# Issuing the two head halves of an RWKV-7 mixer one after the other instead of alternating them

## The edit

Three things are reordered; the products and their operands stay. The scores' matmuls, and VectorE's evictions of them, go through all blocks of the first half before the second. The third, fourth and sixth solve product are looped by half first, and within the fourth and sixth the product with the state `s1` (64 rows) follows directly on the products with 128 rows that it is added to. The score semaphores are numbered accordingly.

```diff
--- before.py
+++ after.py
@@ -237,7 +237,7 @@
         def score_no(l, g, hh, part):
 
 
-            return (l * G + g) * 6 + 2 * part + hh
+            return (l * G + g) * 6 + 3 * hh + part
 
 
 
@@ -974,20 +974,18 @@
                 def scores(g):
 
                     r = g % 2
-                    for c in range(2):
-                        for hh in range(2):
-                            p = 2 * hh + c
-                            dve.wait_ge(s["score_mm"], score_no(l, g, hh, c) + 1)
+                    for hh in range(2):
+                        for p in (2 * hh, 2 * hh + 1):
+                            dve.wait_ge(s["score_mm"], score_no(l, g, hh, p % 2) + 1)
                             TTop(sc[:, r, p].rearrange("p (b n) -> p b n", b=2),
                                  bank[p][:].rearrange("p (b n) -> p b n", b=2),
                                  up_mask[:].rearrange("p z n -> p (z n)").unsqueeze(1).to_broadcast(
                                      [P, 2, 2 * P]), ALU.mult).then_inc(s["score_taken"], 1)
-                    for hh in range(2):
                         dve.wait_ge(s["score_mm"], score_no(l, g, hh, 2) + 1)
-                        TTop(dd[:, r, 2 * hh:2 * hh + 2],
-                             bank[4 + hh][:, 0:2 * P].rearrange("p (c n) -> p c n", c=2),
-                             level1[:].unsqueeze(1).to_broadcast([P, 2, P]), ALU.mult
-                             ).then_inc(s["score_taken"], 1)
+                        last = TTop(dd[:, r, 2 * hh:2 * hh + 2],
+                                    bank[4 + hh][:, 0:2 * P].rearrange("p (c n) -> p c n", c=2),
+                                    level1[:].unsqueeze(1).to_broadcast([P, 2, P]), ALU.mult
+                                    ).then_inc(s["score_taken"], 1)
                     dve.wait_ge(s["score_taken"], score_no(l, g, 1, 2) + 1)
                     link(TTop(dT[:, r], sc[:, r, :, 0:P], levelT[:, 0:1].to_broadcast([P, 4, P]), ALU.mult))
                     ident4 = ident[:].unsqueeze(1).to_broadcast([P, 4, P])
@@ -1396,29 +1394,26 @@
                     def free(n):
 
                         if g % 2:
-                            pe.wait_ge(s["score_taken"], score_no(l, g - 1, 0, 0) + n + 1)
+                            pe.wait_ge(s["score_taken"], score_no(l, g - 1, 0, n) + 1)
 
                     if g == 2:
                         pe.wait_ge(s["yT_act"], 2 * l + 1)
                         pe.wait_ge(s["yT_dve"], 2 * l + 1)
-                    halves = [(hh, slice(hh * HD, (hh + 1) * HD)) for hh in range(2)]
-                    for c in range(2):
-                        tok = slice(c * P, (c + 1) * P)
-                        for hh, ch in halves:
-                            free(2 * c + hh)
-                            mm(bank[2 * hh + c][:, 0:2 * P], icl[ch, g, tok], zr[ch, g, c], start=True, stop=True)
-                        for hh, ch in halves:
-                            mm(bank[2 * hh + c][:, 2 * P:4 * P], rkv[ch, 4 + g, tok], zr[ch, g, c], start=True,
+                    for hh in range(2):
+                        ch = slice(hh * HD, (hh + 1) * HD)
+                        for c in range(2):
+                            tok = slice(c * P, (c + 1) * P)
+                            p = 2 * hh + c
+                            free(3 * hh + c)
+                            mm(bank[p][:, 0:2 * P], icl[ch, g, tok], zr[ch, g, c], start=True, stop=True)
+                            mm(bank[p][:, 2 * P:4 * P], rkv[ch, 4 + g, tok], zr[ch, g, c], start=True,
                                stop=True).then_inc(s["score_mm"], 1)
-                    for c in range(2):
-                        tok = slice(c * P, (c + 1) * P)
-                        for hh, ch in halves:
-                            if c == 0:
-                                free(4 + hh)
+                        free(3 * hh + 2)
+                        for c in range(2):
+                            tok = slice(c * P, (c + 1) * P)
                             last = mm(bank[4 + hh][:, tok], zr[ch, g, c, 0], icl[ch, g, tok], start=True,
                                       stop=True)
-                            if c == 1:
-                                last.then_inc(s["score_mm"], 1)
+                        last.then_inc(s["score_mm"], 1)
 
                 def sb_scores(hd):
 
@@ -1526,26 +1521,24 @@
                     if pair == 0:
                         sb_z(SOLVE_SLOTS[0])
                     pe.wait_ge(s["solve_act"], 4 * base + 2)
-                    halves = [(hh, slice(hh * HD, (hh + 1) * HD)) for hh in range(2)]
-                    for r in range(2):
-                        for hh, ch in halves:
-                            mm(bank[2 + hh][ch, r * HD:(r + 1) * HD], bktok[:, 0, vcol(r, hh)],
-                               usb[:, 0, 2 * r + hh], start=True, stop=False)
-                        for hh, ch in halves:
-                            last = mm(bank[2 + hh][ch, r * HD:(r + 1) * HD], bktok[:, 1, vcol(r, hh)],
-                                      vtok[:, 0, vcol(r, hh)], start=False, stop=True)
+                    for hh in range(2):
+                        ch = slice(hh * HD, (hh + 1) * HD)
+                        for r in range(2):
+                            o = bank[2 + hh][ch, r * HD:(r + 1) * HD]
+                            mm(o, bktok[:, 0, vcol(r, hh)], usb[:, 0, 2 * r + hh], start=True, stop=False)
+                            last = mm(o, bktok[:, 1, vcol(r, hh)], vtok[:, 0, vcol(r, hh)], start=False,
+                                      stop=True)
                     last.then_inc(s["solve_mm"], 1)
                     if pair == 0:
                         sb_arg(SOLVE_SLOTS[0] - 1)
                     pe.wait_ge(s["solve_dve"], base + 1)
                     for hh in range(2):
+                        ch = slice(hh * HD, (hh + 1) * HD)
                         for r in range(2):
-                            mm(bank[4 + hh][:, r * HD:(r + 1) * HD], sc[:, r, 2 * hh + 1, 2 * P:3 * P],
-                               vtok[:, 1, vcol(r, hh)], start=r == 0, stop=False, skip_group_check=True)
-                    for r in range(2):
-                        for hh, ch in halves:
-                            last = mm(bank[4 + hh][:, r * HD:(r + 1) * HD], zr[ch, 2 * pair + r, 1, 0],
-                                      s1[ch, r], start=False, stop=True, skip_group_check=True)
+                            o = bank[4 + hh][:, r * HD:(r + 1) * HD]
+                            mm(o, sc[:, r, 2 * hh + 1, 2 * P:3 * P], vtok[:, 1, vcol(r, hh)], start=True,
+                               stop=False)
+                            last = mm(o, zr[ch, 2 * pair + r, 1, 0], s1[ch, r], start=False, stop=True)
                     last.then_inc(s["solve_mm"], 1)
                     if pair == 0:
                         sb_o(SOLVE_SLOTS[1] - 2)
@@ -1557,20 +1550,18 @@
                     if pair == 0:
                         sb_z(SOLVE_SLOTS[1])
                     pe.wait_ge(s["solve_act"], 4 * base + 4)
-                    out = lambda hh, ch, r, c: bank[1 + hh][ch, (2 * r + c) * P:(2 * r + c + 1) * P]
-                    for r in range(2):
-                        for c in range(2):
-                            for hh, ch in halves:
-                                mm(out(hh, ch, r, c), usb[:, c, 2 * r + hh], sc[:, r, 2 * hh + c, P:2 * P],
-                                   start=r + c == 0, stop=False, skip_group_check=True)
-                            for hh, ch in halves:
-                                mm(out(hh, ch, r, c), vtok[:, c, vcol(r, hh)],
-                                   sc[:, r, 2 * hh + c, 3 * P:4 * P], start=False, stop=c == 0,
-                                   skip_group_check=True)
-                    for r in range(2):
-                        for hh, ch in halves:
-                            last = mm(out(hh, ch, r, 1), s1[ch, r], zr[ch, 2 * pair + r, 1, 1], start=False,
-                                      stop=True, skip_group_check=True)
+                    for hh in range(2):
+                        ch = slice(hh * HD, (hh + 1) * HD)
+                        for r in range(2):
+                            for c in range(2):
+                                o = bank[1 + hh][ch, (2 * r + c) * P:(2 * r + c + 1) * P]
+                                p = 2 * hh + c
+                                mm(o, usb[:, c, 2 * r + hh], sc[:, r, p, P:2 * P], start=True, stop=False)
+                                last = mm(o, vtok[:, c, vcol(r, hh)], sc[:, r, p, 3 * P:4 * P],
+                                          start=False, stop=c == 0)
+                                if c:
+                                    last = mm(o, s1[ch, r], zr[ch, 2 * pair + r, 1, 1], start=False,
+                                              stop=True)
                     last.then_inc(s["solve_mm"], 1)
                     if pair == 0:
                         sb_arg(SOLVE_SLOTS[1] - 1)
```

## The program it belongs to

```
def step(S, inp):                       # one token, all heads
    r_t, w_t, k_t, v_t, z_t, b_t = inp
    Sz = jnp.einsum('bhvk,bhk->bhv', S, z_t)
    S = S * w_t[:, :, None, :] + Sz[..., None] * b_t[:, :, None, :] + v_t[..., None] * k_t[:, :, None, :]
    return S, jnp.einsum('bhvk,bhk->bhv', S, r_t)
```

## Baseline

| | |
|---|---|
| time, median of 3 | 1966.7 us (1964.91 to 1967.05) |
| the profiled execution | 1967.05 us, span 1965.3 us |
| mean granted TensorE clock | 0.964 |
| busy: PE, DVE, ACT, POOL | 1852.5, 1253.7, 1000.6, 94.5 us |
| chain that ended last: PE, DVE, ACT | 88%, 6%, 3% |

### One profiled run, no edit

How to read it: one execution, slowest core, us unless ns; L and a number is a source line. 1 busy time by engine, 2 the same in 40 slices (tenths; PEclk the granted TensorE clock), 3 DMA queues, 4 the chain that set the end, 5 groups by cost and what they waited for, 6 DMA issues and landing times.

```text
span 1965.3 us, 23895 instructions
## 1 busy us (share of the span) xinstructions
PE 1852.5 (94%) x8892; PEld 1480.4 (75%) x8892; DVE 1253.7 (64%) x1298; ACT 1000.6 (51%) x1094; POOL 94.5 (5%) x125
## 2 busy tenths in 40 slices
PE   6989897999979989896999999999999999999997
PEld 5868765888868778755887887878878788788785
DVE  1244435544431453426888878888888788888886
ACT  1313225343332322224776767767767677676765
POOL 3012200000000120300000000000000000000000
PEclk9989988999989997986999999999999999999998
DMA  4420007555514300006999999999999999999994
GB/s 169 141 87 1 1 1 239 192 178 192 178 34 137 114 34 1 1 28 218 353 367 311 365 356 317 367 312 360 367 308 365 334 339 367 306 366 356 318 365 166
DMA packets 321404, 442.77 MB, mean 225 GB/s; under 512 B 6804, under 2 KB 271121, under 8 KB 321361
## 3 DMA queue, kind: packets, MB, share of 16 engines
q1 hardware_dynamic: 320196, 438.76, 65.8%
q0 software_dynamic: 1040, 3.38, 0.5%
q10 hardware_dynamic: 124, 0.03, 0.0%
HBM read 441.09 MB, written 1.05 MB: 225 GB/s over the span
## 4 chain that ended last, share of the span: by engine, by line
PE 88%; DVE 6%; ACT 3%; DMA 1%; issue 1%; POOL 0%; SPq 0%; ACTq 0%; DVEq 0%; POOLq 0%
PE bank L1616 13%; PE bank L1618 13%; PE bank L1617 13%; PE bank L1312 7%; PE bank L1640 7%; PE bank L1638 7%; PE bank L1639 7%; PE bank L1582 3%; PE bank L1499 2%; PE bank L1497 2%; PE bank L1713 2%; PE bank L1624 2%; PE bank L1366 1%; PE bank L1750 1%; DVE sc L981 1%; PE bank L1486 1%
## 5 line engine op out<-in xcount | busy, mean ns | idle before, releaser
L1100 DVE TENSOR_TENSOR gu_lo<-raw_gu,gu_hi 128x2048 fp32r<-128x2048 f32 x256 | 574.3, 2284 | 10.1 <-ACT gu_hi L824 9.1
L1616 PE MATMUL bank<-gu_hi,xT_hi 128*128 128x512 f32 x1128 | 450.2, 399 | 6.7 <-DVE xT_lo L905 4.5
L1617 PE MATMUL bank<-gu_lo,xT_hi 128*128 128x512 f32 x1128 | 446.3, 396 | 0.0
L824 ACT CAST gu_hi<-raw_gu 128x2048 fp32r<-128x2048 f32 x224 | 416.4, 1909 | 8.7 <-DMA raw_gu<-in_moe_up 8.7
L1105 DVE TENSOR_TENSOR d_lo<-raw_d,d_hi 128x2048 fp32r<-128x2048 f32 x127 | 291.0, 2291 | 132.2 <-ACT d_hi L830 112.3
L1618 PE MATMUL bank<-gu_hi,xg_lo 128*128 128x512 f32 x904 | 357.9, 396 | 0.0
L830 ACT CAST d_hi<-raw_d 128x2048 fp32r<-128x2048 f32 x112 | 213.8, 1909 | 218.1 <-PE bank L1640 218.1
L1616 PEld LDWEIGHTS bank<-gu_hi,xT_hi 128*128 128x128 f32 x1128 | 212.3, 188 | 59.3 <-DVE xT_lo L905 4.9
L1617 PEld LDWEIGHTS bank<-gu_lo,xT_hi 128*128 128x128 f32 x1128 | 212.3, 188 | 52.4 <-issue 1.7
L1638 PE MATMUL bank<-d_hi,hT_hi 128*128 128x512 f32 x560 | 232.3, 415 | 1.7 <-DVE d_lo L1105 1.7
L1640 PE MATMUL bank<-d_hi,hT_lo 128*128 128x512 f32 x560 | 221.5, 396 | 0.0
(11 more groups left out here) (310 smaller groups left out, 1940.0 us busy)
## 6 DMA issues: line engine op xcount, KB each, us to landing
raw_gu<-in_moe_gate SPq DMA_DIRECT2D x114, 1024.0 KB, 6.2
raw_gu<-in_moe_up SPq DMA_DIRECT2D x114, 1024.0 KB, 8.8
raw_d<-in_moe_down SPq DMA_DIRECT2D x113, 1024.0 KB, 7.7
raw_gu<-in_w_in SPq DMA_DIRECT2D x12, 2048.0 KB, 8.1
raw_gu<-in_ff_gate SPq DMA_DIRECT2D x14, 1024.0 KB, 5.1
raw_gu<-in_ff_up SPq DMA_DIRECT2D x14, 1024.0 KB, 7.6
raw_d<-in_ff_down SPq DMA_DIRECT2D x14, 1024.0 KB, 5.0
raw_gu<-in_w_out SPq DMA_DIRECT2D x4, 2048.0 KB, 8.4
```

The lines of the kernel that those rows point to most:

```text
L824: nc.scalar.copy(gu_hi[:, v, k], raw_gu[:, v, k]).then_inc(moe.gu_hi, 1)
L1100: TTop(gu_lo[:, slot, k], raw_gu[:, slot, k], gu_hi[:, slot, k].bitcast(F32), ALU.subtract).then_inc(q.gu_lo, 1)
L1616: mm(bank[v][:], hi, gu_hi[:, slot, k], start=k == 0, stop=False)
L1617: mm(bank[v][:], hi, gu_lo[:, slot, k], start=False, stop=False)
```

## A guess before measuring

The prediction took the recurrent mixers' dependent chain across TensorE, VectorE and ScalarE, not DMA, as the bound. Scores +3 us, four solves about +25 us, less 5 us of clock, gave +23 us: 1989 us, range 1977 to 2000 us.

## Timing with the edit

The kernel now needs 1.2% more time.

The changed kernel took 1991.9 us (median of 4, 1990.65 to 1996.13) against 1966.9 us before (median of 4): 1.0115 times as long, 95% interval 1.0088 to 1.0142, or +25.0 us.

What follows compares the result with a forecast made beforehand.

Steps and rivals of the forecast that it cites:

- largest step: Solves of both layers: head halves issued one after the other lose side-by-side running, 1.7 us plus about 1.3 us per solve.
- the lost side-by-side running of the halves: Recurrent mixer: alternating head halves run side by side; one after the other, each such pair was expected to cost twice as much.
- the changes of row height: Solves: some 12 more switches between 128-row and 64-row matmuls add 2.4 us per head pair at full clock.
- The eight rounds of 128-row products: Solves, per head pair: eight rounds of 0.21 us gain 1.7 us when the halves no longer alternate.
- The state product (the third) and the closing 64-row products of the fourth and sixth: Solves, per head pair: the state product and the two closing products gain about 1.3 us from issuing halves in turn.
- The price of a change of height: TensorE in the solves: two records cost 0.42 us with a switch instead of 0.22 us without.
- two slow solves: Second solve of each layer, at half clock before: the change costs more there, say 7 us until the clock rises.
- The way to a faster kernel that was weighed: Fuller TensorE holds full clock through merges and solves: about 1961 us; chance of faster by over 0.2%: 0.03.
- Its 15 us from the slow solves: Part of the faster case: slow solves at full clock return 15 us, besides about 11 us from the merges.
- The scores: Scores in both mixers: reordering mostly hidden behind VectorE's 2.46 us of masks; about +0.8 us, four times, +3 us.
- The 5 us that were to come back through the clock: First merges after the scores, at 0.55 clock: busier TensorE ahead may shorten the slow part; 5 us taken off.

## Afterwards

### Why the time was right and its largest step wrong

The time was forecast as 1989 us, slower by about 22 us through TensorE's solves; it was 1991.9 us, 25.0 us slower. The place was right: with the solve products alone reordered the kernel took 1995.8 us, with the scores alone 1966.3 us, against 1967.5 us for the kernel before. That the sum came so close is in part luck, as two errors cancelled: the lost side-by-side running of the halves was put too high and the changes of row height (TensorE going from 128-row to 64-row matmuls or back) too low.

**The main cause is the change of row height; the loss of the side-by-side halves is the smaller part.** With all twelve added changes per pair, and the 128-row products of the two halves still side by side, the kernel took 1992.9 us, +24.8 us, and in its profiled execution the four solves grew by 16.9 us. With the halves one after the other in the solves and no added change of height it took 1976.4 us, +8.9 us, and the solves grew by 7.9 us. In the changed kernel with the 64-row products put last again, and the halves still one after the other, it took 1971.6 us, some 20 us less than the changed kernel and no measurable difference from the kernel before (1968.0 us there). In the solves, each measured alone, the changes of height thus cost about twice what the halves cost. The medians don't add up exactly (24.8 and 8.9 us alone, 28.3 us with the solve products reordered as in the change), and the four executions with the twelve changes lie between 1988.6 and 1999.6 us.

The price hangs on the change and not on the number of matmuls: in the sixth product at full clock a 64-row stretch between 128-row products takes 0.36 us until the next start with two records of one half (twelve changes added), and 0.36 us with four of both halves (four changes added, the halves alternating).

**The step that failed: 3.0 of 5.4 us per solve at full clock were given to the halves, 12 us for four solves.** With the halves in turn and no added change of height, a solve at full clock grew by 1.65 us (17.80 to 19.45 us), and the four together by 7.9 us. The eight rounds of 128-row products cost 1.4 us instead of the forecast 1.7 us, since 16 pairs of records fill 3.26 us where they filled 1.89 us. The state product (the third) and the closing 64-row products of the fourth and sixth were put at 1.3 us and cost 0.3 us: the state product took 0.90 us instead of 0.61 us, and the closing ones, in one block, lost nothing (eight records in 0.59 against 0.58 us in the sixth). The forecast had taken for granted that every alternating pair ran side by side; it was read from the scores and the 128-row products, and the closing 64-row products do not bear it out.

**The price of a change of height was right at full clock: 0.2 us forecast, 0.19 us measured.** Twelve of them cost 2.29 us in a solve at full clock. At a low clock they cost 4.88, 5.77 and 3.97 us per solve, and here the forecast was too low: it gave them 2.4 us in each solve, and 1.6 us more for everything in each of two slow solves. The kernel before had three slow solves, not two: the first solve of layer 1 took 28.18 us at a mean granted clock of 0.58, that of layer 0 17.80 us at 1.00. The forecast for a slow solve with everything in it was 7 us; in the changed kernel these three solves grew by 8.18, 5.82 and 5.97 us.

The Trainium skill, TensorEngine Tiling (Array Packing), section Tiling Modes, says: "Changing tiling mode (not just tile) drains the TensorE". The trace agrees that a change costs time: two records behind the same height start 0.22 us after these, a 64-row product between 128-row ones takes 0.36 us until the next begins. That a drain is the reason no run here shows.

**The clock came back late.** In the second solve of layer 0 the sixth product of the changed kernel began at half clock, and its records go at full pace only in the last microsecond of 9.4 us; with the 64-row products last the same stretch took 5.1 us at a mean granted clock of 0.72, against 0.55. TensorE's records lie back to back in both, so busy time doesn't tell them apart. The forecast let the clock rise on its way through the slow solves. The way to a faster kernel that was weighed, full clock through all merges and solves, did not come about: the merges of the first pairs stayed slow (0.53 in layer 0). Its 15 us from the slow solves do not follow from the row named for it either, as 6.0 us at 0.50 would return 3.0 us at full clock.

**The scores were close.** They were forecast at +0.8 us per pair, hidden behind VectorE's masks for the rest; they grew by 0.58 us, though two records now take 0.43 us where four took 0.45 us. The Trainium skill, TensorEngine Tiling (Array Packing), section Overview, gives tiles of 64 rows up to twice the rate. The trace agrees there: four alternating records in 0.45 us, two of one half in 0.43 us. The 5 us that were to come back through the clock came as 3.8 us, in the merges of the second pairs (41.24 to 39.85 us and 42.31 to 39.85 us) and not in those of the first, where the forecast had read its slow merges. The granted clock after the scores of the second pair rose from 0.78 to 1.00 in layer 0 and from 0.65 to 1.00 in layer 1.

**What stays open.** In the profiled execution the first solve of layer 0 grew by 10.4 us, since its granted clock fell to 0.5 in the fourth product. At full clock, 1.65 us and 2.29 us would make about 4 us (an estimate from the two kernels with one part of the change each). The clock also fell in that solve in the kernel without added changes of height (28.36 us), and in the unchanged kernel it was low in the first solve of layer 1 (28.18 us). So this part isn't shown to come from the change, and it may be why the profiled execution lies above the timed ones. No run settles it.

### What to carry to other kernels

Group matmuls by the number of rows they contract over: a 64-row product put between 128-row ones cost 0.19 us per change at full clock, and more where the clock was low; twelve such changes in each of four solves added 16.9 us, against 7.9 us for issuing the halves in turn. Where TensorE would wait anyway a change can cost nothing: two of them filled a 0.23 us wait. Run independent halves alternately where they fill different parts of the array, but price that gain product by product from the starts in the timeline. Before you give a difference to one of two causes that an edit mixes, run each alone: here the forecast of the sum came out, and the part it put first, 12 us for the halves, measured 7.9 us.

### What the runs showed of the hardware that was not expected

- The closing 64-row products, in one block, gained nothing from alternating the halves: eight records in 0.58 us alternating, 0.59 us one half after the other. Between 128-row products it was otherwise: four records of both halves took the same 0.36 us until the next start as two of one half.
- Stretches of TensorE with records back to back stayed at or near half clock: 15.00 us busy of 15.00 us at a mean of 0.54 in a solve of the changed kernel, and 12.00 of 12.00 us at 0.50 in the same solve with the 64-row products last. A stretch that looks full in the profile is no sign of a high granted clock.
- With the scores slower, the merges of the second pairs behind them ran faster: 39.9 us instead of 41.2 and 42.3 us, with only the scores reordered as well as in the full change.
